# Order of the norm of batch 1's rows and of each output tile's own chain in the output projection of batch 0

## What was changed

In `out_order`, for batch 0, the norm's steps for later tiles (`SQ`, `RS`, `SC`) are emitted ahead of `OUT(t)` and so ahead of that tile's copy and square on ScalarE and ahead of `EV` and `ORS` on VectorE. They were behind `OUT`, `XT` and `EV` before, and `SC` was behind `ORS`. The first transposes of a group of four tiles wait for the four banks one at a time, each before the first transpose that writes it, instead of for all four at the start. The order on TensorE is the same, and so is the work.

```diff
         def XT(t):
-            if t % 4 == 0:
-                for k in range(4):
-                    q.wait_ge(bank.take(4 + k, "hT", t // 4, 2 * k + 1))
             q.wait_ge(("xn", t))
             for ic in range(8):
+                if t % 4 == 0 and ic % 2 == 0:
+                    q.wait_ge(bank.take(4 + ic // 2, "hT", t // 4, ic + 1))
                 ins = e.transpose(out=psb[4 + ic // 2][:, ic % 2 * 512 + t % 4 * 128:ic % 2 * 512 + t % 4 * 128 + 128],
                                   in_=M.xn[t % 2][:, ic * 128:(ic + 1) * 128], identity=M.ident)
...
     for t in range(NT):
+        if b == 0 and t + 2 < NT:
+            do("SQ", t + 2)
+            if t % 2:
+                do("RS", (t + 1) // 2)
+                do("SC", t + 1)
+                do("SC", t + 2)
         do("OUT", t)
         if b == 0:
             do("XT", t)
             if t % 4 == 3:
                 do("EV", t // 4)
-            if t + 2 < NT:
-                do("SQ", t + 2)
-            if t % 2 and t + 2 < NT:
-                do("RS", (t + 1) // 2)
         if t % 2:
             do("ORS", t // 2)
-            if b == 0 and t + 2 < NT:
-                do("SC", t + 1)
-                do("SC", t + 2)
             do("YN", t - 1)
             do("YN", t)
```

## The computation

```python
def rms_norm(x, gain):
    xf = x.astype(jnp.float32)
    y = xf * lax.rsqrt(jnp.mean(xf * xf, axis=-1, keepdims=True) + EPS)
    return (y * gain.astype(jnp.float32)).astype(x.dtype)

    h = modulate(rms_norm(x, g_pre[layer]), shift, scale)
    f_in, f_gate, q, k, v, r_gate = jnp.split(h @ w_in[layer], IN_SPLITS, axis=-1)
    q = axial_rotary(split_heads(q), row, col) * QK_SCALE
    k = axial_rotary(split_heads(k), row, col)
    ret, _, _ = bidirectional_retention(q, k, split_heads(v), decay_logit[layer], st_fwd, st_bwd)
    y = jnp.concatenate([fourier_branch(f_in, f_gate, w_fourier[layer]),
                         gated_retention(ret, r_gate, ret_gn_gain[layer])], axis=-1) @ w_out[layer]
    x_next = x + gate * rms_norm(y, g_post[layer])
```

## Where the time went without the edit

| what | before |
|---|---|
| time, median of 3 | 755.4 us (755.36 to 756.83) |
| profiled execution | 758.14 us |
| its span (slowest core, core 2) | 755.8 us |
| spans of the 8 cores | 746.8 to 755.8 us |
| busy share TensorE / VectorE / ScalarE / GpSimd | 81 / 54 / 54 / 14% |
| `out` of batch 0, first `OUT` to the end of the last `XT` | 363.45 to 435.74 us |
| 380 to 390 us: TensorE, VectorE, ScalarE busy; granted clock; DMA share | 8.56, 7.64, 7.21 us; 1.00; 0.96 |
| 400 to 410 us: the same | 8.56, 6.60, 7.26 us; 1.00; 1.00 |
| 420 to 430 us: the same | 8.55, 5.08, 7.11 us; 1.00; 1.06 |

### One profiled run, no edit

One profiled execution on the slowest core, in us unless ns is written; L12 is line 12 of the kernel. 1 busy time (PEld: TensorE's weight loads), 2 busy tenths in 40 slices (PEclk: granted clock), 3 DMA queues, 4 the chain that ended last, 5 costly groups with the idle time before them and its releaser, 6 DMA issues.

```text
span 755.8 us, 13633 instructions; the slowest of 8 cores (746.8 to 755.8 us)
## 1 busy us (share of the span) xinstructions
PE 611.7 (81%) x4272; PEld 355.5 (47%) x4272; DVE 406.2 (54%) x929; ACT 407.3 (54%) x779; POOL 108.0 (14%) x301
## 2 busy tenths in 40 slices
PE   0328667979799797799888899989989898778994
PEld 0315444655566454445444455645646455443441
DVE  2034655675766752412466655665766652424876
ACT  6038844473662952554777656284572852643332
POOL 4000021222213130000012121212213121000000
PEclk9999979999999999999999999999999998999998
DMA  8999556069993047530199996003000018440784
GB/s 184 178 205 309 89 69 101 1 90 162 168 158 67 2 65 101 130 68 1 58 219 214 180 137 87 2 1 112 1 2 2 1 22 136 116 62 1 235 294 166
DMA packets 30305, 79.35 MB, mean 105 GB/s; under 512 B 2966, under 2 KB 13462, under 8 KB 30108
## 3 DMA queue, kind: packets, MB, share of 16 engines
q1 hardware_dynamic: 14988, 49.62, 26.1%
q0 software_dynamic: 15248, 28.88, 25.3%
HBM read 77.99 MB, written 25.17 MB: 136 GB/s over the span
## 4 chain that ended last, share of the span: by engine, by line
PE 57%; DVE 12%; DMA 10%; ACT 10%; issue 9%; POOL 1%; DVEq 1%; another core or an unknown queue 0%; SPq 0%; ACTq 0%; POOLq 0%
PE ps L629 14%; PE ps L705 11%; ACT R L890 8%; PE ps L637 6%; DMA R<-w_in 6%; PE ps L510 6%; PE ps L612 4%; DVE R L1092 4%; DMA R<-R 4%; DVE R L1084 3%; DVE R L1089 2%; PE ps L566 2%; PE ps L657 2%; ACT L890 1%; PE ps L647 1%
## 5 line engine op out<-in xcount | busy, mean ns | idle before, releaser
L890 ACT ACTIVATE R<-ps 128x512 bf16<-128x512 f32 (+6 forms) x366 | 217.2, 626 | 289.2 <-PE ps L629 99.8
L629 PE MATMUL ps<-R 128*128 128x384 bf16 x1024 | 188.8, 333 | 24.0 <-DMA R<-w_in 10.5
L629 PEld LDWEIGHTS ps<-R 128*128 128x128 bf16 x1024 | 97.9, 100 | 87.9 <-issue 33.3
L1084 DVE TENSOR_TENSOR R<-R 128x1024 bf16<-128x1024 bf16 (+4 forms) x212 | 111.9, 567 | 23.3 <-ACT R L890 12.4
L1092 DVE SCALAR_TENSOR_TENSOR R<-R,ps 128x128 f32<-128x128 f32 x240 | 83.3, 347 | 76.6 <-PE ps L657 45.1
L705 PE MATMUL ps<-R 128*128 128x512 bf16 x512 | 113.3, 379 | 0.3 <-DVE R L1084 0.3
L475 POOL CAST R<-R 128x128 bf16<-128x128 f32 x240 | 72.5, 303 | 258.3 <-DVE R L1092 258.2
L890 ACT ACTIVATE R<-R 128x512 bf16<-128x512 bf16 (+7 forms) x164 | 96.1, 624 | 6.5 <-DMA R<-x 2.2
L1084 DVE TENSOR_TENSOR R<-ps,R 128x512 bf16<-128x512 f32 (+2 forms) x82 | 50.3, 633 | 57.4 <-PE ps L540 48.2
L705 PEld LDWEIGHTS ps<-R 128*128 128x128 bf16 x512 | 49.4, 98 | 57.6 <-issue 1.3
L890 ACT ACTIVATE R<-ps,R 128x128 bf16<-128x128 f32 (+1 forms) x138 | 56.4, 517 | 24.9 <-DVE R L1092 23.8
(11 more groups left out here) (70 smaller groups left out, 505.7 us busy)
## 6 DMA issues: line engine op xcount, KB each, us to landing
R<-x SPq DMA_DIRECT2D x48, 512.0 KB, 7.1
out<-R POOLq DMA_DIRECT2D x16, 512.0 KB, 9.3
out<-R SPq DMA_DIRECT2D x16, 512.0 KB, 4.1
R<-w_in POOLq DMA_DIRECT2D x6, 1024.0 KB, 18.9
R<-w_ada POOLq DMA_DIRECT2D x8, 512.0 KB, 24.0
R<-w_out POOLq DMA_DIRECT2D x2, 2048.0 KB, 18.6
R<-R SPq DMA_DIRECT2D x64, 64.0 KB
R<-ctx SPq DMA_DIRECT2D x4, 512.0 KB, 14.6
```

Source lines behind the costliest of these rows:

```text
L629: ins = e.matmul(ps[k][:, 0:384], M.hT[:, ic, t * 128:(t + 1) * 128], W(ic, 1024 + h * 512, 1408 + h * 512), start=ic == 0, stop=ic == 7)
L890: return e.activation(out=out, in_=in_, func=func, **kw)
L1084: return e.tensor_tensor(out=out, in0=in0, in1=in1, op=op)
```

## Forecast, written ahead of the run

TensorE was taken to bound batch 0's output stage; 9.7 - 2.6 - 1 = 6.1 us saved, all on the path, gave 749.5 us, with a range of 746.5 to 754 us.

## Measured

Run time stayed within half a per cent, down by 0.39%.

Over 20 runs each, the changed kernel took 753.97 us in the median and the kernel before 756.75 us. The ratio is 0.9961, with a 95% interval of 0.9943 to 0.9979: faster by 0.39%, about 2.9 us (1.6 to 4.3). The forecast was 5.9 us less. The direction held and the time lies 0.03 us inside the range, at its upper edge, but the gain is half of what was forecast.

What follows compares the result with a forecast made beforehand.

Steps and rivals of the forecast that it cites:

- The waits that go: Output stage of batch 0: seven waits of TensorE's transposes for scaled rows of x go, worth 9.7 us.
- The bank wait: Batch 0's output stage: one scale (0.71 us) ahead of the eviction costs about 0.9 us three times, 2.6 us.
- The late loads: Loads of x in batch 0's output stage: 1 us lost, together with the start of batch 1.
- way to the other side: Denser output stage slows loads to 13 us, stores hold up batch 1: about 758 us; chance of slower 0.07.
- The start of batch 1: Where TensorE goes straight on after batch 0's output stage: a loss within the 1 us shared with late loads.

## Looking back

### Why the prediction was right and wrong

The change moved square, root and scale of batch 1's x tiles ahead of each output tile. The prediction was: TensorE bounds the output stage of batch 0; seven waits of its transposes for scaled rows of x go, worth 9.7 us; 2.6 us come back as a wait for PSUM banks and 1 us through late loads of x and at the start of batch 1; 6.1 us remain. Measured, 9.7 us go, 3.9 us come back as the bank wait and 2.7 us through late loads, and 2.9 us remain (1.6 to 4.3). Both come back on one path: in the new order VectorE empties the transposes' banks only after it has scaled a pair of x tiles, and that scale waits for ScalarE and for the load.

**The waits that go: right.** Before, the stage took 72.1 us on every core, and 8.6 us of it were TensorE's transposes waiting seven times for the scaled rows. After, that kind of wait is gone. With the loads of x left out of the changed kernel, the stage took 66.2 us on all eight cores, 5.9 us less, and TensorE's only waits for another engine were those for banks, in three groups. The subtraction was off by a little: 16 tiles of 3.9 us leave 9.9 of the 72.3 us that it started from, and 9.7 of the 72.1 us from the first output matmul to batch 1's first matmul.

**The bank wait: right in kind, too small.** It was put at 0.9 us three times, 2.6 us, because one scale of 0.71 us was thought to stand ahead of the eviction; its own figures, 4.6 less 3.9 us, give only 0.7 us, 2.1 in all. Both scales of the pair stand ahead, 1.42 us, since the root they need ends only as the fourth tile's transposes start. For the same reason the scaled rows were not ready about 4 us before the transposes want them, but 2.1 us (382.53 against 384.68). An undisturbed group takes 5.19 us from output tile to output tile where 3.90 is the step: 1.29 us each, 3.9 us in all, 1.3 us more than forecast.

**The late loads: the step that failed.** They were given, together with the start of batch 1, 1 us; they cost 2.7 us in the mean of the cores (68.9 us for the stage in the changed kernel, 66.2 with the loads left out) and up to 5.4 us on one. This is the larger part of the missing gain, 1.7 of 3.0 us; the bank wait is the rest. The prediction had named late loads as its way to the other side, with loads of 13 us, but by another path: a late load would hold up the output tile's copy and its banks, and the stores would hold up batch 1. No output matmul waited for ScalarE on any core, and batch 1 lost nothing. Two things were missed:

- The new order hangs the eviction of the transposes' four banks behind the scales, and these behind the load of the later tile. On core 4 x tile 13 took 16.7 us to land. Its square began 3.5 us later beside the transposes than in the first group, and the banks, full since 415, were first touched at 419.70. That made 3.5 us on TensorE. A wait of 3.0 us for x tile 11, with no eviction behind it, had cost TensorE nothing. With VectorE's eviction put back ahead of the norm, and square and root left early, the stage took 67.6 or 67.7 us on all cores although ScalarE still waited up to 5.5 us for x and single loads took up to 15.4 us, and the kernel took 0.9939 of before (0.9918 to 0.996). No core waited for x in that run as long as the four slowest of the changed kernel, 7.1 to 9.9 us, so for waits of that length the path rests on the timeline of core 4 and on the steps of all eight cores, which differ only at this one eviction and the output tile behind it.
- TensorE's clock fell too. On core 4 the next output tile ran at a granted clock of 0.50 and took 5.30 us instead of 3.62. On four of eight cores this added 1.3 to 2.5 us, 0.85 us in the mean of the eight. In the runs with the loads left out, with the stores cut and with the eviction put back the granted clock in this stage was 1.00 on every core.

Why the loads are late: with the accumulating stores cut to a sixteenth and all loads in place, loads of x landed in 4.2 us in the median instead of 9.4, and the stage was 66.2 us, 66.3 on one core. The stores and loads together kept the DMA engines at a share of 0.99 and 1.02 (core 4, 380 to 400 and 400 to 420 us). In the old order the same loads cost the stage nothing: without them it took 72.0 or 72.1 us on every core as before, and the kernel 0.9994 of before (0.9977 to 1.001).

With the measured terms the sum is 9.7 - 3.9 - 2.7 = 3.1 us, beside 3.2 us in the mean of the stage and 2.9 us (1.6 to 4.3) in the kernel. That the time lies in the forecast range, by 0.03 us, says little for the forecast: the range held any gain from 1.4 us on, counted from the 755.4 us that it started from, and the kernel before took 756.75 us in these runs.

**The start of batch 1** was named with the loads in the term of 1 us. No loss is there: from its first matmul to the end the eight cores took 317.6 us in the mean before and 316.4 after, in one profiled execution each.

### What to carry to other kernels

When a step that waits for a load is moved ahead of other work on an in-order engine, the work behind it can inherit the load's worst time, not its median: list what stands behind it, and ask above all what frees buffers that the bound engine wants. Here a wait of 3.0 us with no eviction behind it cost TensorE nothing, and one of 2.0 us with an eviction behind it ended in a stop that cost 3.5 us. Where the DMA engines are already at a share of 1, read the load times by window and for all cores; here, on core 4, the last loads took three to four times as long as the first. A stage whose length was equal on all cores before (72.0 to 72.1 us) and unequal after (66.2 to 71.6) was the sign of such a dependence here. Taking the transfer away told its price, and taking away what it competes with told its cause.

### What the runs showed of the hardware

The accumulating stores took more of the DMA engines per byte than the loads of x. With the loads left out, the engines were busy at a share of 0.70 and 0.82 (380 to 400 and 400 to 420 us, core 5) while they moved 111 and 117 GB/s. With the stores cut to a sixteenth, they were busy at 0.57 and 0.32 (core 4) while they moved 145 and 61 GB/s. By these windows a byte of the first mix took 1.2 to 1.8 times the engine time of a byte of the second, which is an estimate: the windows hold what is left of the other kind and a few other transfers.

The lower clock came behind little work of TensorE and not behind rest alone. On core 4 it followed waits of 2.2 us and three times 0.6 us with two transposes between them, and on core 7 waits of 0.8 us and three times 0.6 us. On core 0 three waits of 0.6 us in a row, and everywhere the regular two of 0.3 and 0.6 us, were followed by full speed.
